# The front of a hybrid decoder layer by token halves, with short-convolution units and output weights moved in the mixer

## The chip, the cores and the metric

The kernel is one program that runs on all 8 cores of one Trainium2 chip, each core on its own sequence (2048 prompt tokens of width 1024) and on 16 of the 128 sample tokens. Nothing is exchanged between cores. The metric is the device time in microseconds (us) of the slowest core. TensorE is PE here, VectorE is DVE, ScalarE is ACT, GpSimd is POOL, and SP is the engine that only issues DMAs and waits.

## What is computed

```python
def hybrid_mixer(u, st_ssm, st_ssd_conv, st_sc_conv, w_in, ssd_conv_w, ssd_conv_b,
                 ssd_dt_bias, ssd_a_log, ssd_d, ssd_norm_w, sc_conv_w, w_out):
    proj = u @ w_in
    z, xbc, dt_raw, g_b, g_c, h = jnp.split(proj, SPLITS, axis=-1)
    xbc, new_ssd_conv = causal_dwconv(xbc, st_ssd_conv, ssd_conv_w, ssd_conv_b)
    xbc = jax.nn.silu(xbc).astype(jnp.float32)
    xs, bs, cs = jnp.split(xbc, [D_SSD, D_SSD + SSD_GROUPS * SSD_STATE], axis=-1)
    ...
    dt = jax.nn.softplus(dt_raw.astype(jnp.float32) + ssd_dt_bias.astype(jnp.float32))
    a = -jnp.exp(ssd_a_log.astype(jnp.float32))
    ...
    y = y.reshape(bsz, l, D_SSD) * jax.nn.silu(z.astype(jnp.float32))
    ...
    sc, new_sc_conv = causal_dwconv(g_c * h, st_sc_conv, sc_conv_w)
    y_sc = g_b * sc
    out = jnp.concatenate([y_ssd, y_sc], axis=-1) @ w_out
    return out, new_ssm.astype(u.dtype), new_ssd_conv, new_sc_conv

def conv_ffn(u, st_ffn, w_ffn_in, ffn_conv_w, ffn_conv_b, w_down):
    gate, up = jnp.split(u @ w_ffn_in, [D_FF], axis=-1)
    gate, new_st = causal_dwconv(gate, st_ffn, ffn_conv_w, ffn_conv_b)
    return (jax.nn.silu(gate) * up) @ w_down, new_st

```

Around them, `x = x + hybrid_mixer(rms_norm(x))`, `x = x + conv_ffn(rms_norm(x))` and a last `rms_norm`. The state-space scan between the two computes h_t = exp(dt_t a) h_(t-1) + dt_t x_t B_t^T and y_t = C_t h_t per head in chunks of 128 tokens.

`causal_dwconv` is a depthwise convolution over the last 4 (xbc), 3 (short convolution) or 3 (FFN) tokens, and also returns its last input rows as new state. A sample token takes the same way with given states.

## The kernel before

Each engine runs a program of its own, written out by hand and executed in order. Instructions wait on semaphores. `gate` (L370) is a barrier of all five programs, and before it six such barriers cut the work into seven stages:

1. **Norm (0 to 65 us).** 17 tiles of 128 tokens (the last of 16 sample tokens) are loaded (SP, ring of 3 tiles `p1x`), squared and summed (ACT), turned into a reciprocal root (POOL), scaled (DVE), transposed (PE, L826) and copied to `xnT` (DVE). All constants and `raws_x`, `raws_s` are loaded ahead of the first tile.
2. **dt (65 to 89 us).** Projection of 16 columns, softplus on ACT, transposes to `dt_tok`.
3. **xbc (89 to 256 us).** 12 blocks of 128 features, each over all 2048 tokens: PE projects five token blocks (`project`, L814), ACT copies them to `p2raw` (two buffers), computes the first tap (`first_tap`), DVE adds three taps (`xbc_taps`, L1503), ACT takes the silu, PE transposes to tokens (`xbc_to_tokens`, L863), DVE copies the result to `x_tok` or `B_tok`. In PE's loop the projection of block `it` is ahead of the transposes of block `it - 3`, and in ACT's loop the copies of block `it` are ahead of the first tap of `it - 1` and the silu of `it - 2`. The sample rows follow: DVE's taps over `raws_x`, three copies to the one buffer `p2sx`, each sent out by SP before the next.
4. **Mixer (256 to 656 us).** 18 rounds. Round r treats chunk r and r - 1 of the state-space scan, and with them some of the 32 units of the short convolution (8 feature blocks by 4 token blocks; a unit is three projections `gc`, `h`, `gb` on PE, a copy and a first tap on ACT, and on DVE two products and two taps). `UNITS_IN` (L391) says how many units a round has. The weights of a feature block come through the ring `wrb` of five tiles, loaded by POOL. `w_out` for the state-space half is loaded as float32 into `wo_f` (two buffers, SP, L533) and scaled by ACT (`out_weights`, L1338), the other half `wo_b` by two DMAs of POOL (L749) in round 16. The last two columns of each block of the short convolution go out straight from `u` (SP, L524), in SP's program ahead of `wo_f`. At the end PE transposes the final state, ACT copies it to `t1`, SP sends it out.
5. **Output projection (656 to 806 us)**, with residual, norm, transposes and the sample tokens' scan (`sample_state`, states of 8 MB in and out). SP issues the scratch copies `scr_*`, three state tiles, `x_in(1)`, `x_in(2)`, `c_nffn`, then the four reads `dec_q` to `C_q`.
6. **FFN (806 to 1176 us)** and 7. **down projection and final norm (1176 to 1392 us)**.

Of the kernel before, what the change touches and what calls it, by code (L numbers as in the profile page):

```python
# [12 lines left out]
T = 2048  # L13
# [87 lines left out]
class Sbuf:  # L101
# [3 lines left out]
    def __init__(self, nc):  # L105
# [10 lines left out]
        def ring(name, n, shape, dt):  # L116
            return [put(name + "abcdefgh"[j], shape, dt) for j in range(n)]
# [23 lines left out]
        self.ycat_s = put("ycat_s", [128, 8, NS], BF16)  # L141
        at_xn = top["at"]
# [140 lines left out]
class Psum:  # L283


    def __init__(self, nc):
# [4 lines left out]
        self.p1T = phase(("p1Ta", 512), ("p1Tb", 512))  # L291
        *self.p2b, self.p2T = phase(*[("p2b" + "abcdef"[j], 512) for j in range(6)], ("p2T", 1024))
# [9 lines left out]
class Sems:  # L302
# [3 lines left out]
    def __init__(self, nc):  # L306
# [9 lines left out]
        self.l_const, self.v_const, self.a_ca = sem("l_const"), sem("v_const"), sem("a_ca")  # L316
# [28 lines left out]
        self.p_smp, self.a_smp, self.d_scp = sem("p_smp"), sem("a_smp"), sem("d_scp")  # L345
        self.d_wof, self.a_wo, self.d_wob = ring("d_wof", 2), sem("a_wo"), sem("d_wob")
# [19 lines left out]
        self.d_wd, self.d_y = sem("d_wd"), ring("d_y", 2)  # L366
        self.p_p6b, self.v_p6y, self.a_p6sq, self.l_p6r, self.v_p6o = sem("p_p6b"), sem("v_p6y"), sem("a_p6sq"), sem("l_p6r"), sem("v_p6o")
# [9 lines left out]
def p2_place(m, nb):  # L377
    return 6 + 5 * m + max(0, m - 1) + nb


def p2_place_st(m):
    return 6 + 5 * (m + 1) + m + (5 if m + 1 < 12 else 0)


def p2_place_sx(q):
    return 6 + 72 + q
# [4 lines left out]
UNITS_IN = [2, 2, 1] * 5 + [2, 2, 3]  # L391
# [98 lines left out]
def sync_program(e, d, b, s):  # L490

    for o, i in ((b.c_nssd, d.nssd_f), (b.c_d, d.d_h), (b.c_alog, d.alog_bc), (b.c_dtb, d.dtb), (b.c_cwx, d.cw_xbc),
                 (b.c_cbx, d.cb_xbc), (b.c_cws, d.cw_sc), (b.c_cwf, d.cw_ffn), (b.c_cbf, d.cb_ffn)):
        e.dma_start(out=o[:], in_=i).then_inc(s.d_const, 16)
    for o, i in ((b.raws_x, d.st_xbc_f), (b.raws_s, d.st_sc_f)):
        e.dma_start(out=o[:], in_=i).then_inc(s.d_raws, 16)
# [3 lines left out]
    e.dma_start(out=b.c_nmix[:], in_=d.nmix_bc).then_inc(s.d_norm, 16)  # L500

    for i in range(NT):
        if i >= 3:
            e.wait_ge(s.v_p1n, i - 2)
        e.dma_start(out=b.p1x[i % 3][0:rows(i), :], in_=d.x_rows(i)).then_inc(s.d_x[i % 3], 16)
# [3 lines left out]
    gate(e, s, 2)  # L509
    for m in range(12):  # L510
        e.wait_ge(s.a_p2b, p2_place_st(m) + 1)
        e.dma_start(out=d.xbc_p[:, m * 128:(m + 1) * 128], in_=b.p2st[m % 2][:]).then_inc(s.d_p2st[m % 2], 16)
    for q in range(3):
        e.wait_ge(s.a_p2b, p2_place_sx(q) + 1)
        e.dma_start(out=d.xbc_s[:, 2, q * 512:(q + 1) * 512], in_=b.p2sx[:]).then_inc(s.d_p2sx, 16)
# [55 lines left out]
    for i in range(3):  # L571
        state_in(i)
# [1371 lines left out]
```

## Time and profile before

| | us |
|---|---|
| median of 3 runs | 1401.49 (1399.28 to 1428.62) |
| profiled execution, time | 1393.35 |
| its span on the slowest core (core 5) | 1392.2 (cores 1382.3 to 1392.2) |
| PE / DVE / ACT / POOL busy, share of the span | 77% / 52% / 38% / 19% |
| mean granted clock of PE | 0.922 of 2.4 GHz |

The busy share says how long an engine had an instruction, not whether the instruction was needed at that moment. Six stages follow each other behind barriers, so a change is read in its stage: from the last wait that ends there. Durations below are of the profiled execution.

### The profile page before, as it was taken

To read this page: it belongs to the slowest core of one execution; us is meant where nothing else is said; L and a number is where in the kernel's file an instruction comes from. 1 tells how busy PE (TensorE), PEld (TensorE's weight loads), DVE (VectorE), ACT (ScalarE), POOL (GpSimd) and SP (SyncE) were. 2 spreads that over 40 slices of the span, in tenths; PEclk is the share of its full clock that TensorE was granted. 3 is DMA by queue.
4 is the path that set the end of the run, shared out by engine and by line. 5 is a ranking of instruction groups with operands and counts; after the bars stand their busy time and mean duration, and the time that the engine had idled before them with its cause. 6 is when DMAs were issued, how large, how long until landed. Compare 5 with 4: busy or idle time off the path is not lost.

```text
span 1392.2 us, 17679 instructions; the slowest of 8 cores (1382.3 to 1392.2 us)
## 1 busy us (share of the span) xinstructions
PE 1067.3 (77%) x5937; PEld 502.7 (36%) x5937; DVE 726.6 (52%) x702; ACT 533.0 (38%) x757; POOL 268.1 (19%) x308
## 2 busy tenths in 40 slices
PE   1358774488797988871799969989999893099996
PEld 1223332243343434330344434444444441044442
DVE  3604777487877878740599614454444543022222
ACT  2335554366566565623123325434444341000111
POOL 2201000134434443400366210000000000000000
PEclk9979998699999999995899989999999997599998
DMA  6415100230120112065699432222222212822232
GB/s 166 127 31 91 24 8 1 41 16 9 24 16 9 23 24 17 8 73 149 200 324 318 143 63 31 39 31 36 34 34 36 31 24 50 152 77 105 98 114 80
DMA packets 37896, 100.06 MB, mean 72 GB/s; under 512 B 7712, under 2 KB 9728, under 8 KB 36880
## 3 DMA queue, kind: packets, MB, share of 16 engines
q0 software_dynamic: 13392, 30.97, 15.6%
q1 hardware_dynamic: 24416, 67.95, 15.5%
q8 instruction: 51, 0.84, 0.3%
q14 instruction: 37, 0.30, 0.1%
HBM read 103.39 MB, written 26.92 MB: 94 GB/s over the span
## 4 chain that ended last, share of the span: by engine, by line
PE 52%; DVE 14%; DMA 11%; ACT 9%; issue 8%; POOL 2%; SPq 2%; ACTq 1%; DVEq 0%; POOLq 0%
DVE p2acca L1503 3%; DVE p2accb L1503 3%; PE p5ua L814 3%; PE p5ub L814 3%; PE p5uc L814 3%; PE p5gb L814 3%; PE p5gd L814 3%; PE p5ga L814 3%; PE p5ud L814 3%; DMA wd<-w_down_t 3%; PE p5gc L814 3%; PE p6ba L1175 3%; PE Ra L814 2%; PE p6bd L1175 2%; PE p6bc L1175 2%
## 5 line engine op out<-in xcount | busy, mean ns | idle before, releaser
L1503 DVE SCALAR_TENSOR_TENSOR p5acca<-p5rawa,c_cwf,p5acca 128x2048 f32<-128x2048 f32 x22 | 51.7, 2351 | 113.0 <-ACT p5acca L1182 111.5
L1503 DVE SCALAR_TENSOR_TENSOR p5accb<-p5rawb,c_cwf,p5accb 128x2048 f32<-128x2048 f32 x22 | 51.7, 2351 | 83.1 <-ACT p5accb L1182 82.0
L1175 PE MATMUL p6ba<-wd,hff 128*128 128x512 bf16 (+1 forms) x198 | 45.7, 388 | 48.7 <-DMA wd<-w_down_t 48.7
L1503 DVE SCALAR_TENSOR_TENSOR p2acca<-p2rawa,c_cwx,p2acca 128x2048 f32<-128x2048 f32 x18 | 42.3, 2351 | 42.3 <-ACT p2acca L1182 41.0
L1182 ACT ACTIVATE p6ja<-p6ya 128x1024 bf16<-128x1024 f32 (+1 forms) x9 | 9.5, 1057 | 125.4 <-DVE p6ya L1500 125.4
L1182 ACT ACT_TABLE_LOAD x36 | 46.2, 1283 | 19.6 <-DMA c_cbf<-cb_ffn 7.7
L1503 DVE SCALAR_TENSOR_TENSOR p2accb<-p2rawb,c_cwx,p2accb 128x2048 f32<-128x2048 f32 x18 | 42.3, 2350 | 18.5 <-ACT p2accb L1182 17.3
L708 POOL TENSOR_TENSOR xdd<-x_tok,dec_all 128x1024 bf16<-128x1024 bf16 x16 | 34.9, 2183 | 67.7 <-DVE x_tok L1497 67.7
L1503 DVE SCALAR_TENSOR_TENSOR acca<-u,c_cws,acca 128x512 f32<-128x512 f32 x32 | 46.1, 1439 | 2.9 <-ACT acca L1182 1.0
L695 POOL TENSOR_TENSOR tD<-x_tok,c_d 128x1024 bf16<-128x1024 bf16 x16 | 30.4, 1900 | 85.6 <-PE Y L985 83.2
L1175 PEld LDWEIGHTS p6ba<-wd,hff 128*128 128x128 bf16 (+1 forms) x198 | 19.4, 99 | 73.6 <-issue 51.3
L1503 DVE SCALAR_TENSOR_TENSOR accb<-u,c_cws,accb 128x512 f32<-128x512 f32 x32 | 43.7, 1366 | 2.7 <-ACT accb L1182 1.0
L1175 PE MATMUL p6bb<-wd,hff 128*128 128x512 bf16 (+1 forms) x198 | 44.2, 379 | 0.0
L1175 PE MATMUL p6bd<-wd,hff 128*128 128x512 bf16 x176 | 39.3, 379 | 0.0
L1175 PE MATMUL p6bc<-wd,hff 128*128 128x512 bf16 x176 | 39.3, 379 | 0.0
L1500 DVE TENSOR_TENSOR p6ya<-p6ba,p6xa 128x512 f32<-128x512 f32 x3 | 2.1, 691 | 65.6 <-PE p6ba L1175 55.9
L1182 ACT ACTIVATE p6jb<-p6yb 128x1024 bf16<-128x1024 f32 x8 | 8.5, 1057 | 70.6 <-DVE p6yb L1500 70.6
L762 POOL TENSOR_TENSOR oba<-dtx_q,B_q 128x1024 f32<-128x1024 f32 x8 | 17.6, 2198 | 83.2 <-DMA C_q<-scr_C 76.7
L1055 PE MATMUL p4sa<-ident_f,xs_T 128*16 128x128 f32 x8 | 2.0, 406 | 36.7 <-SPq L372 36.7
L1182 ACT ACTIVATE yn<-t 128x512 bf16<-128x512 f32 x32 | 19.9, 622 | 23.9 <-DVE t L1497 23.9
L702 POOL TENSOR_TENSOR hT<-hT,dec_all 128x1024 f32<-128x1024 f32 x15 | 28.7, 1912 | 0.1
L814 PE MATMUL p5ga<-xn2T,wrca 128*128 128x512 bf16 (+1 forms) x96 | 22.8, 382 | 6.5 <-DMA wrca<-w_ffn_t 6.5
(613 smaller groups left out, 2596.3 us busy)
## 6 DMA issues: line engine op xcount, KB each, us to landing
wd<-w_down_t POOLq DMA_DIRECT2D x5, 1024.0 KB, 24.3
ssm_s<-oba SPq DMA_DIRECT2D x8, 512.0 KB, 5.8
ssm_s<-obb SPq DMA_DIRECT2D x8, 512.0 KB, 5.5
y_p<-p6oa SPq DMA_DIRECT2D x8, 512.0 KB, 2.9
y_p<-p6ob SPq DMA_DIRECT2D x8, 512.0 KB, 2.9
p1xa<-xp SPq DMA_DIRECT2D x6, 512.0 KB, 4.4
p4xa<-xp SPq DMA_DIRECT2D x6, 512.0 KB, 6.5
x_d<-p4ya SPq DMA_DIRECT2D x6, 512.0 KB, 3.4
```

Of the source, the lines that this page charges most:

```text
L695: e.tensor_tensor(out=heads(b.tD[:]), in0=heads(b.x_tok[:, c, :]), in1=b.c_d[:].unsqueeze(2).to_broadcast([128, 16, 64]), op=ALU.mult).the ...
L702: e.tensor_tensor(out=heads(b.hT[:]), in0=heads(b.hT[:]), in1=per_head(c, 1), op=ALU.mult).then_inc(s.l_hT, 1)
L708: e.tensor_tensor(out=heads(b.xdd[:]), in0=heads(b.x_tok[:, c, :]), in1=per_head(c, 0), op=ALU.mult).then_inc(s.l_xdd, 1)
L762: e.tensor_tensor(out=b.ob[i % 2][:].rearrange("p (r n) -> p r n", r=8), in0=bc3(b.dtx_q[:, i * 8:i * 8 + 8], 8, 128), in1=b.B_q[:].unsque ...
L814: last = e.matmul(out[0:cols, 0:n], lhsT=w[:, k, 0:cols], rhs=src[:, k, c0:c0 + n], start=(k == 0), stop=(k == 7))
L1055: last = e.transpose(ps.p4s[q % 2][0:NS, j * 128:j * 128 + cols], src, b.ident_f[0:cols, 0:cols])
L1175: last = e.matmul(bank[0:n, :], lhsT=b.hff[:, k, c0:c0 + n], rhs=b.wd[:, k, hf * 512:(hf + 1) * 512], start=(k == 0), stop=(k == NFT - 1))
L1182: e.activation(out=out, in_=in_, func=func, **kw).then_inc(sem, 1)
L1500: e.tensor_tensor(out=out, in0=in0, in1=in1, op=ALU.add).then_inc(sem, 1)
L1503: e.scalar_tensor_tensor(out=out, in0=in0, scalar=scalar, in1=in1, op0=ALU.mult, op1=op1).then_inc(sem, 1)
```

## The change

The first three stages become one, with four barriers left in all. The tokens are treated in two halves of 1024. Twelve feature blocks by two halves make 24 units k. `x` tiles have four buffers and are loaded ahead of the constants, and the twelve weight tiles have a buffer each and are loaded from the start. The first eight tiles are normed ahead of unit 0, the other nine one by one inside the iterations k = 0 to 9. For a unit, PE projects 1024 columns into one of three pairs of banks, ACT copies them to `raw` (three buffers) in one instruction, computes the first tap, later the silu and the copy to `x_tok` or `B_tok` (DVE's before). POOL carries the three columns at the seam and keeps the last ones, which SP writes to `xbc_p` by twelve DMAs of scattered elements. The dt projection is inside iteration 12, its softplus after iteration 26, the sample columns are projected once after unit 23.

In the mixer, rounds 0 to 15 have 2 and 1 units in turn, round 16 has three, round 17 five. The two last columns of a block are copied to `stp` by DVE, and SP sends all of them at the end. SP starts the loads of `wo_f` (four buffers) as soon as the scan is over, ACT scales six of the eight inside round 17, and the state's transposes and its copy are inside round 17 too. `wo_b` is loaded by halves in rounds 16 and 17. In the output projection SP issues the reads `dec_q` to `C_q` ahead of `x_in(2)` and the state tiles. Later stages change only the names of semaphores.

```diff
-UNITS_IN = [2, 2, 1] * 5 + [2, 2, 3]
...
+UNITS_IN = [2, 1, 2, 1, 2, 1, 2, 1, 2, 1, 2, 1, 2, 1, 2, 1, 3, 5]
 UNITS = [list(range(sum(UNITS_IN[:r]), sum(UNITS_IN[:r + 1]))) for r in range(NCH + 2)]
...
+    def x_in1(i):
+        if i >= 4:
+            e.wait_ge(s.v_p1n, i - 3)
+        e.dma_start(out=b.p1x[i % 4][0:rows(i), :], in_=d.x_rows(i)).then_inc(s.d_p1x[i % 4], 16)
+
+    x_in1(0)
+    e.dma_start(out=b.c_nmix[:], in_=d.nmix_bc).then_inc(s.d_norm, 16)
+    for i in range(1, 8):
+        x_in1(i)
...
+    for i in range(8, NT):
+        x_in1(i)
...
     for k in range(8):
-        if k >= 2:
-            e.wait_ge(s.a_wo, k - 1)
-        e.dma_start(out=b.wo_f[k % 2][:], in_=d.w_out_t[:, k, :]).then_inc(s.d_wof[k % 2], 16)
-    e.wait_ge(s.a_fin, 1)
-    e.dma_start(out=d.ssm_p.rearrange("(j q) n -> q j n", q=128),
-                in_=b.t1[:].rearrange("p (j n) -> p j n", j=8)).then_inc(s.d_fin, 16)
+        if k == 4:
+            e.wait_ge(s.a_fin, 1)
+            e.dma_start(out=d.ssm_p.rearrange("(j q) n -> q j n", q=128),
+                        in_=b.t1[:].rearrange("p (j n) -> p j n", j=8)).then_inc(s.d_fin, 16)
+        if k >= 4:
+            e.wait_ge(s.a_wo, k - 3)
+        e.dma_start(out=b.wo_f[k % 4][:], in_=d.w_out_t[:, k, :]).then_inc(s.d_wof[k % 4], 16)
+    e.wait_ge(s.v_stp, 8)
+    for m in range(8):
+        e.dma_start(out=d.sc_p[:, m * 128:(m + 1) * 128].rearrange("r p -> p r"), in_=b.stp[:, m, :],
+                    allow_slow_non_contiguous=True).then_inc(s.d_scp, 16)
...
     x_in(0)
+    e.dma_start(out=b.c_nffn[:], in_=d.nffn_bc).then_inc(s.d_norm, 16)
+    x_in(1)
...
-    for i in range(3):
-        state_in(i)
-    x_in(1)
-    x_in(2)
-    e.dma_start(out=b.c_nffn[:], in_=d.nffn_bc).then_inc(s.d_norm, 16)
     e.wait_ge(s.d_scr, 16 * 6)
     for o, i in ((b.dec_q, d.scr_dec), (b.dtx_q, d.scr_dtx), (b.B_q, d.scr_B), (b.C_q, d.scr_C)):
         e.dma_start(out=o[:], in_=i.rearrange("b (q r) -> (b q) r", q=8)).then_inc(s.d_q, 16)
...
+    def load_x_tile(m):
+        if m >= 4:
+            e.wait_ge(s.d_w[m % 4], 16 * (m // 4))
+        e.dma_start(out=b.wra[m][:], in_=d.w_in_t[m]).then_inc(s.d_w[m % 4], 16)
...
+    for m in range(4):
+        load_x_tile(m)
+    for j in range(3):
+        e.memset(b.raw[j][:, 0:3], 0.0).then_inc(s.l_head, 1)
+    for i in range(8):
+        rstd1(i)
+        load_x_tile(4 + i)
+    e.dma_start(out=b.wdt[:], in_=d.w_dt).then_inc(s.d_wdt, 16)
...
-        if r == NCH:
-
-            e.wait_ge(s.p_cb, NCH)
+        if r >= NCH:
+
+            if r == NCH:
+                e.wait_ge(s.p_cb, NCH)
             e.wait_ge(s.p_y2, 2 * (NCH - 1))
-            for q in range(2):
-                e.dma_start(out=b.wo_b[:, 4 * q:4 * q + 4, :], in_=d.w_out_t[:, 8 + 4 * q:12 + 4 * q, :]).then_inc(s.d_wob, 16)
-    gate(e, s, 4)
...
+    def project_unit(k):
+        half, m = divmod(k, 12)
+        out = pair("unit", k)
+        if k < 12:
+            e.wait_ge(s.d_w[m % 4], 16 * (m // 4 + 1))
+        for nb in range(2):
+            e.wait_ge(s.v_xnT, half * 8 + 4 * nb + 4)
+            c0 = half * 1024 + nb * 512
+            for kk in range(8):
+                last = e.matmul(out[:, nb * 512:(nb + 1) * 512], lhsT=b.wra[m][:, kk, :], rhs=b.xnT[:, kk, c0:c0 + 512],
+                                start=(kk == 0), stop=(kk == 7))
+        last.then_inc(s.p_raw, 1)
...
+    def unit_to_tokens(k):
+        half, m = divmod(k, 12)
+        if m >= 10:
+            return
+        pv = turn("x", k)[:].bitcast(BF16)
+        src = b.xacc[k % 3][:].bitcast(BF16)[:, 0:1024] if m < 8 else b.BT[:, m - 8, half * 1024:(half + 1) * 1024]
+        e.wait_ge(s.a_sil, k + 1)
+        for c in range(8):
+            last = e.transpose(pv[:, c * 128:(c + 1) * 128], src[:, c * 128:(c + 1) * 128], b.ident_b[:])
+        last.then_inc(s.p_xT, 1)
+
...
+    for k in range(27):
+        if k >= 3:
+            unit_to_tokens(k - 3)
+        if 1 <= k < 10:
+            normed_to_features1(7 + k)
+        if k == 12:
+            for q in range(3):
+                project_dt(q)
+        if k < 24:
+            project_unit(k)
+        if k == 23:
+            project_samples()
...
+    def raw_unit(k):
+        e.wait_ge(s.p_raw, k + 1)
+        if k >= 3:
+            e.wait_ge(s.v_xtap, 3 * (k - 2))
+            e.wait_ge(s.l_tail, k - 2)
+        act(b.raw[k % 3][:, 3:1027], ps.PJ[front_pair("unit", k) % 3][:], AF.Copy, s.a_raw)
...
+    def first_tap_unit(k):
+        m = k % 12
+        e.wait_ge(s.a_raw, k + 1)
+        e.wait_ge(s.l_head, min(k + 1, 3) if k < 12 else k - 8)
+        if k >= 3:
+            e.wait_ge(s.a_sil, k - 2)
+            if (k - 3) % 12 < 8:
+                e.wait_ge(s.p_xT, FRONT_X.index(k - 3) + 1)
+        act(b.xacc[k % 3][:], b.raw[k % 3][:, 0:1024], AF.Identity, s.a_xtap, bias=b.c_cbx[:, m:m + 1], scale=b.c_cwx[:, m, 0:1])
+
...
+    for i in range(8):
+        square1(i)
+    for k in range(27):
+        if k == 0:
+            e.wait_ge(s.d_const, 16 * 9)
+        if k == 12:
+            for q in range(3):
+                dt_rows(q)
+        if k < 24:
+            raw_unit(k)
+        if k >= 3:
+            unit_tokens(k - 3)
+        if k < 9:
+            square1(8 + k)
+        if k < 24:
+            first_tap_unit(k)
+        if 2 <= k < 26:
+            silu_unit(k - 2)
+
...
-        for k in ks[2:]:
+        for n, k in enumerate(ks[2:]):
             gate_c(k)
             first_tap(k)
-    for k in range(8):
+            if r == NCH + 1:
+                if n == 0:
+                    e.wait_ge(s.p_fin, 1)
+                    e.wait_ge(s.a_yn, 2 * NCH)
+                    act(b.t1[:], ps.SG[:], AF.Copy, s.a_fin)
+                out_weights(2 * n)
+                out_weights(2 * n + 1)
+    for k in range(2 * len(UNITS[NCH + 1][2:]), 8):
         out_weights(k)
...
+    def taps_unit(k):
+        m, acc = k % 12, b.xacc[k % 3]
+        e.wait_ge(s.a_xtap, k + 1)
+        for j in range(1, 4):
+            if j >= 2:
+                e.wait_ge(s.v_xtap, 3 * k + j - 1)
+            scaled(acc[:], b.raw[k % 3][:, j:j + 1024], b.c_cwx[:, m, j:j + 1], acc[:], ALU.add, s.v_xtap)
...
+    def last_columns(k):
+
+        if k % 4 == 3:
+            e.wait_ge(s.v_h, k + 1)
+            e.tensor_copy(b.stp[:, k // 4, :], b.u[:, 1024:1026]).then_inc(s.v_stp, 1)
```

## Rows read from the trace of the kernel before

**Rows 1.** Stretches: length, busy (instructions) of PE, PEld, DVE, ACT, POOL; clock, DMA share, GB/s

```profile
20.00:62.00 42.00, 15.17 (x120) 11.62 (x120) 29.03 (x31) 18.04 (x32) 14.65 (x33) 1.00 0.56 166
...
112.00:160.00 48.00, 37.84 (x225) 18.13 (x223) 31.61 (x15) 25.22 (x33) 4.00 (x8) 0.93 0.35 61
```

**Rows 2.** The chain that ended last: start us, us, what

```profile
8.74 9.52 DMA p1xa<-xp
...
181.57 1.98 ACT p2acca L1182
183.64 2.36 DVE p2acca L1503
...
193.20 1.98 ACT p2accb L1182
...
622.88 9.88 DMA wo_fb<-w_out_t
...
669.38 7.67 DMA C_q<-scr_C
```

**Rows 3.** Timeline, eighth norm tile: start, us, engine, line, op, tiles [idle before]

```profile
39.84 1.01 PE L826 MATMUL p1Tb<-ident_b,p1nb 128*128 128x128 bf16 x8 [1.88 <-DVE p1nb L1503]
```

**Rows 4.** Timeline of PE and ACT where the xbc stage ends and the mixer begins

```profile
232.19 1.87 PE L863 MATMUL p2T<-ident_b,BT 128*128 128x128 bf16 x16 [8.88 <-ACT BT L1182]
233.85 0.42 PE L854 MATMUL p2bf<-ident_f,p2rawb 128*3 128x128 f32 x1
...
249.57 0.57 ACT L1182 ACTIVATE p2sx<-p2ba 16x512 f32<-16x512 f32 x1
...
256.86 1.19 PE L885 MATMUL SG<-da_tok,lst_f 128*128 128x256 f32 x2 [20.77 <-SPq L372]
```

**Rows 5.** ACT by shape: out<-in, elements, count, busy us, mean ns, idle before

```profile
L1182 ACT ACTIVATE p2acca<-p2rawa,c_cbx,c_cwx 128x2048 f32<-128x2048 f32 x6 | 12.7, 2119 | 0.0
...
L1182 ACT ACTIVATE x_tok<-Ra 128x1024 bf16<-128x1024 bf16 x6 | 6.0, 1008 | 0.0
```

**Rows 6.** PE timeline of xbc: blocks of eight matmuls and sixteen transposes

```profile
95.17 3.57 PE L814 MATMUL p2ba<-xnT,wraa 128*128 128x512 bf16 x8 [7.23 <-DMA wraa<-w_in_t]
98.53 1.96 PE L814 MATMUL p2bb<-xnT,wraa 128*128 128x512 bf16 x8
...
122.06 3.12 PE L814 MATMUL p2bf<-xnT,wrad 128*128 128x512 bf16 x8 [3.48 <-ACT p2rawa L1182]
...
154.11 1.05 PE L863 MATMUL p2T<-ident_b,p2acca 128*128 128x128 bf16 x16
...
168.55 1.89 PE L814 MATMUL p2bf<-xnT,wrad 128*128 128x512 bf16 x8 [3.35 <-ACT p2rawa L1182]
170.28 1.89 PE L814 MATMUL p2ba<-xnT,wrad 128*128 128x512 bf16 x8
```

**Rows 7.** The stretch of the first block of rows 6, columns as in rows 1

```profile
95.00:98.60 3.60, 3.43 (x9) 1.27 (x10) 0.00 (x0) 0.00 (x0) 0.00 (x0) 0.50 1.03 184
```

**Rows 8.** Timeline of the dt stage: first and last of its chain

```profile
77.58 1.92 ACT L1182 ACTIVATE sp_a<-dtT 16x2064 f32<-16x2064 f32 x1
...
88.04 0.39 ACT L1182 ACTIVATE dt_tok<-p2bf 128x256 f32<-128x256 f32 x1 [4.51 <-PE p2bf L837]
```

**Rows 9.** DVE timeline: scores of three successive mixer rounds, first instruction after the barrier

```profile
466.87 0.41 DVE L1497 TENSOR_TENSOR CBm<-Rb,tri_f 128x256 bf16<-128x256 f32 x1
488.10 0.41 DVE L1497 TENSOR_TENSOR CBm<-Ra,tri_f 128x256 bf16<-128x256 f32 x1
507.22 0.42 DVE L1497 TENSOR_TENSOR CBm<-Rd,tri_f 128x256 bf16<-128x256 f32 x1 [0.49 <-PE Rd L936]
...
656.16 0.29 DVE L1497 TENSOR_TENSOR raws_s<-ssc 128x128 f32<-128x128 f32 x1 [36.20 <-SPq L372]
```

**Rows 10.** Timeline of SP's queue at the end of the mixer

```profile
615.39 0.37 SPq L524 DMA_DIRECT2D sc_p<-u  x1
615.95 6.88 SPq L533 DMA_DIRECT2D wo_fa<-w_out_t  x1
```

More of the change, by code:

```diff
@@ L815, in project, with turn @@
         last.then_inc(sem, 1)
-    e.wait_ge(s.v_const, 1)
-    for i in range(NT):
+    def turn(what, n):
+        at = FRONT_AT[what, n]
+        if at >= 2:
+            was, m = FRONT_TURNS[at - 2]
+            if was == "n":
+                e.wait_ge(s.v_xnT, m + 1)
+            elif was == "x":
+                e.wait_ge(s.a_xtok, FRONT_X.index(m) + 1)
+            elif was == "dt":
+                e.wait_ge(s.a_dt, 4)
+            else:
+                e.wait_ge(s.a_sx, m + 1)
+        return front_bank(ps, (what, n))
@@ new lines, in unit_to_tokens, with project_dt @@
+    def unit_to_tokens(k):
[8 more added lines that the diff above has]
+        last.then_inc(s.p_xT, 1)
+    def project_dt(q):
+        out = pair("dt", q)
+        if q == 0:
+            e.wait_ge(s.d_wdt, 16)
+        if q == 2:
+            e.wait_ge(s.v_xnT, NT)
+        for nb in range(2 if q < 2 else 1):
+            c0, n = (q * 1024 + nb * 512, 512) if q < 2 else (T, NS)
+            for kk in range(8):
+                last = e.matmul(out[0:16, nb * 512:nb * 512 + n], lhsT=b.wdt[:, kk, :], rhs=b.xnT[:, kk, c0:c0 + n],
+                                start=(kk == 0), stop=(kk == 7))
+        last.then_inc(s.p_dt, 1)
@@ L835, in tensor_program @@
+    bank = turn("dt", 0)
     e.wait_ge(s.v_dt, 1)
     for c in range(NCH):
[L837 to L849 removed]
@@ L866, in tensor_program @@
-    for it in range(15):
-        if it < 12:
-            xbc(it)
-        if 0 <= it - 3 < 10:
-            xbc_to_tokens(it - 3)
-        if 0 <= it - 1 < 12:
-            xbc_state(it - 1)
+        last = e.transpose(bank[:, c * 16:(c + 1) * 16], b.dtT[0:16, c * 128:(c + 1) * 128], b.ident_f[0:16, 0:16])
+    last.then_inc(s.p_dt, 1)
     for q in range(3):
-        bank = p2_bank(p2_place_sx(q))
-        e.wait_ge(s.a_p2b, p2_place(11, 4) + 1)
+        bank = turn("sx", q)
+        e.wait_ge(s.a_xsm, 1)
@@ L1035, in tensor_program @@
             gate_b(ks[1] - 1)
+        if r == NCH + 1:
+            e.wait_ge(s.v_hT, 2 * NCH)
+            e.wait_ge(s.a_exp, 2 * NCH)
+            for j in range(8):
+                last = e.transpose(ps.SG[:, j * 128:(j + 1) * 128], b.hT[:, j * 128:(j + 1) * 128], b.ident_f[:])
+            last.then_inc(s.p_fin, 1)
         for k in ks[2:]:
@@ L1041, in tensor_program @@
     gate_b(31)
[L1042 to L1047 removed]
+    gate(e, s, 2)
     def to_tokens(q, tiles, cols):
@@ L1246, in xbc_silu @@
[L1246 to L1263 removed]
+    e.wait_ge(s.p_xsm, 1)
```

499 lines of the change are left out of this document (228 added, 271 removed).

## Prediction

> **What bounds the kernel now.** I read the table by stretches first. In the norm stage (20 to 62 us) no engine is busy for more than 70% of the time and DMA has a share of 0.56. In the xbc stage (112 to 160) PE is busy for 79% and DVE for 66%: neither is the bound, something alternates [rows 1]. The chain of waits says what. In the norm stage the first tile's load is issued at 8.74 and lands 9.5 us later. In the xbc stage a block follows the last after 193.20 - 181.57 = 11.6 us, and within it come ACT's first tap (1.98), three DVE taps (2.36 each), then ACT's four copies for the next block: ACT and DVE take turns, and PE fits into it. After the mixer the chain runs through the loads of `wo_f` (one of 9.88) and, in the output projection, through the reads behind `C_q` (7.67) [rows 2]. The later stages are not touched.
>
> **The front, start.** The first `x` tile's load is now the first issue of SP, up to 7.7 us earlier than at 8.74 [rows 2]. The eighth tile's transposes end at 40.85 [rows 3], so at 33 if nothing else changed. But 11 weight tiles of the same bytes now load beside the tiles. In 42 us at a share of 0.56 some 15 tiles came [rows 1], 1.6 us of DMA each: 11 more are 17 us. Bounds: 33 (all in free DMA time) and 50 (all in series). With about nine tiles and eleven weight tiles the DMA has 31 us of work after a first latency of some us, so I take 39. The fourth `x` buffer helps inside these bounds. The constants follow `x` tile 7 and land before they are needed.
>
> **The front, units.** Here the order of the two programs decides. PE in iteration k: transposes of unit k - 3, transposes of norm tile 7 + k (k up to 9), projection of unit k. ACT in iteration k: copy of unit k, copy of k - 3 to tokens, square (k up to 8), first tap of k, silu of k - 2. The transposes of unit k - 3 wait for its silu, which is the last instruction of ACT's iteration k - 1, and the projection is queued behind them. ACT's iteration k begins with the copy that waits for this projection. So PE and ACT take turns, and three banks or buffers don't help. That PE holds work back behind a waiting transpose is seen at the end of the xbc stage: it waits 8.88 us for the silu of `BT`, and only then does the small transpose of `p2raw` at 233.85 run, whose data was long there [rows 4]. Before, the projection stood ahead of the transposes.
>
> ACT's share of a turn: two copies of 1024 at 1.0; the first tap half of 2.12 (2048) and a fixed part, so 1.2; the silu like a copy [rows 5]. With 0.1 of overlap at each border that is 3.95, and with a square (like a copy) 5.0. PE's share: a block of eight matmuls in a run takes 1.73 to the next (168.55 to 170.28), the last 1.89: 3.6; eight transposes, half of 1.05: 0.5 [rows 6]. Two handovers between the engines: 0.3, an estimate after the 0.08 between the end of ACT's tap (181.57 + 1.98) and DVE's start at 183.64 [rows 2], and as much again for PE. In every turn PE has been idle for 4.2 to 5.3 us. After idle the first two blocks take 3.57 + 1.96 instead of 3.62, so 1.9 more [rows 6], and the granted clock there is 0.50, which is 1.2 GHz [rows 7]. After an idle time of 3.48 a block took 3.12, after one of 3.35 it took 1.89 [rows 6]: so it is not sure. As the idle time is longer here I let each restart pay. (The 1.00 of the norm stage [rows 1] can't be used: its eight transposes take 1.01, as long as sixteen in rows 6.)
>
> The Trainium skill, "TensorE: Matmul & The Clock Gate", section "HAM oscillation — how this bites in real kernels", has a rule against this change: a loop in which TensorE works in short bursts and waits between them falls back to the low clock in each wait and starts every burst slowly. By that rule all 21 restarts pay, 21 x 1.9 = 40 us; by the two rows, of which one paid, it would be 20 us and the forecast 1411.
>
> A turn is then 3.95 + 0.3 + 0.5 + 3.6 + 1.9 = 10.2, and with square and norm transposes 5.0 + 0.3 + 1.0 + 3.6 + 1.9 = 11.8. From the copy of unit 0 to that of unit 23: k = 1 to 3, 33 (the norm tile's way over POOL and DVE is as long as the missing transposes); 4 to 9, 6 x 11.8 = 71; 10 and 11, 20.5; 12 with the dt projection of 4 x 1.73 + 0.4, 17.5; 13 and 14, where there is nothing to transpose and ACT runs alone, 7; 15, 9.3; 16 to 23, 82. Sum 240. The copy of unit 0 starts at 39 + 5.5 = 44.5 (its projection is at the low clock), that of unit 23 at 285.
>
> **The front, tail.** Copy, tap: 3.0. Three DVE taps of 1024, 1.38 each with the wait between (half of 2.36 and the fixed part): 4.15; silu 1.0: 293. Softplus, transposes and copy of dt, which were behind the norm stage and are now behind the last unit: 77.58 to 88.43, 10.9 [rows 8]. The three `p2sx` copies, each waiting for the store before, to PE's first matmul of the mixer: 249.57 to 256.86, 7.3 [rows 4]. End 311 against 256.9: **54 us more**. The twelve scattered stores of `xbc_p` are issued during softplus and cost nothing; without that cover 12 x 0.46, 5.5. DVE's norm work (the scaling of 1024, 1.3, and a copy) and POOL's `head` and `tail` lie in the turns.
>
> **The mixer.** A round with two units takes 21.2, with one 19.1 [rows 9]. Rounds 0 to 15 lose three units: -5. Rounds 16 and 17 have three more, at three blocks of 1.73: +15.6. Together +10.5. ACT's extra work in round 17 (two scalings a unit, each like a first tap of 1024, 1.2, with the unit's own copy and tap some 3.7) fits into 5.2; if a scaling waited for its load, it would hold the next `gcb` copy and through it PE. `last_columns` adds 8 tiny copies beside DVE's idle time.
>
> **Behind the mixer.** Between DVE's last product and the next stage are 36.2 us [rows 9]. SP reaches the first `wo_f` only at 615.95, behind `sc_p` of the last unit, and is held there for 6.9 us, with `wo_b` under way [rows 10]. Now four loads are under way some 25 us before the end, and the state is out. Left is SP's `sc_p` at the end: eight issues at 0.37 and 0.1 between, 3.7, and a landing of up to 2. Gap 5.2: **-31**. In the output projection the reads up to `C_q` stand ahead of 2 MB of other loads: 3 instead of 7.67 [rows 2], and the states start later by that much less; I take -4, bounds 0 and -6.
>
> **Sum.** 54 + 10.5 - 31 - 4 = +29.5. The profiled execution took 1393.35, so 1422.9. The median shown is 8.1 above that execution: **1431**. A measurement of this kernel tells about 2%, 28 us, from no change.
>
> **Rivals.**
> A, *PE runs ahead of ACT* (0.07): the turns don't form, and the busiest engine sets the pace. DVE needs 4.15 a unit and about 2 for each of nine norm tiles: 118 from the first copy, 26 of tail, front 189, -68, and with -24.5 from the rest 1309. For it speaks that neither PE nor ACT is full; it decides where a unit's silu is done before the next projection's turn. Against it stands PE's order and rows 4.
> B, *the clock stays up* (0.14): no restart pays, -40: 1391, no change. For it the block at 168.55 [rows 6], against it the longer idle time.
> C, *the clock is low for the whole turn* (0.08): the second block too takes 3.57, 21 x 1.7 = 36 more: 1467.
> D, *ACT is held by the output weights* (0.05): the loads share DMA with `wo_b`, as now where one takes 9.88 [rows 2]; 15 us of the 31 come back: 1446.
>
> **How the numbers follow.** The forecast has 0.66, with its own range from 1412 to 1452 (start 33 to 50; handovers 0.1 to 0.3 in 21 turns, 4 us; some restarts free). The range of 8 in 10 is 1402 to 1462: beyond it lie A, most of B, C and the edges. Slower by over 2% (above 1429.5): 0.59, from a bit more than half of the forecast, lifted by the small costs that a sum like this leaves out, with C and D. Within 2%: 0.33. Faster: 0.08.
>
> **What would show it.** Each step: the copies of `raw` by ACT follow each other every 10 to 12 us, each waiting for PE, and PE's transposes of `xacc` wait for ACT's silu; PE's projections take over 5 us instead of 3.6, with dips of the granted clock all through the front; the first `raw` copy near 44, the mixer's first matmul near 311; the time from DVE's last product in the mixer to the next stage near 5, and no wait of ACT for `wo_f`. Wrong would make it a front with PE and ACT busy together (A), or turns of 8 us (B).

## The result and the profile after

The changed kernel takes 1479.7 us (median of four runs, 1478.5 to 1486.2), the kernel before 1401.0 beside it: a ratio of 1.058, 95% interval 1.054 to 1.062, so 79 us slower. The forecast was 1431, the range 1402 to 1462: the direction was right, the size was not. The profiled execution has a span of 1478.8 (core 1), 86.6 us more than the 1392.2 before. Rows of after below are of core 1, rows of before of core 5, unless said otherwise. In some runs the cores of one die show a lower granted clock and take longer; the ratios leave these runs out.

Page after: head, granted clock, DMA busy in tenths, and queue of SP:

```profile
span 1478.8 us, 17824 instructions; the slowest of 8 cores (1462.2 to 1478.8 us)
...
PEclk9877888757999998999789998999999999589998
DMA  9311200292101101105559943212222220832322
...
q1 hardware_dynamic: 29144, 67.95, 18.1%
```

DMA is at least 90% busy in the ninth slice (296 to 333 us), where the page's row for bandwidth has 1 GB/s. SP's queue moves the same 67.95 MB as before, in 29144 packets instead of 24416.

Table by stretches, columns as in [rows 1]: front, its tail, mixer.

```profile
43.00:285.00 242.00, 142.18 (x654) 64.06 (x655) 104.11 (x87) 97.52 (x107) 15.29 (x57) 0.82 0.12 26
285.00:342.00 57.00, 7.64 (x117) 5.73 (x115) 9.59 (x15) 17.90 (x19) 0.33 (x2) 0.54 0.91 2
342.00:723.00 381.00, 317.00 (x1820) 145.88 (x1819) 273.79 (x312) 214.93 (x307) 136.64 (x105) 0.92 0.21 35
```

Timelines of ACT and PE in the front: the copies of unit 0, of two units that follow each other with PE's work between, and of unit 23:

```profile
42.91 1.02 ACT L1271 ACTIVATE rawa<-PJa 128x1024 f32<-128x1024 f32 x1 [8.84 <-PE PJa L905]
...
203.20 1.02 ACT L1271 ACTIVATE rawa<-PJa 128x1024 f32<-128x1024 f32 x1 [6.10 <-PE PJa L905]
...
207.35 0.61 PE L917 MATMUL FTa<-ident_b,xaccb 128*128 128x128 bf16 x8 [4.36 <-ACT xaccb L1271]
207.79 5.30 PE L905 MATMUL PJb<-xnT,wrae 128*128 128x512 bf16 x16
...
213.30 1.02 ACT L1271 ACTIVATE rawb<-PJb 128x1024 f32<-128x1024 f32 x1 [6.10 <-PE PJb L905]
...
284.82 1.02 ACT L1271 ACTIVATE rawc<-PJc 128x1024 f32<-128x1024 f32 x1 [6.10 <-PE PJc L905]
```

This is the turn that was forecast: PE waits 4.36 us for ACT's silu, the projection of 16 matmuls then takes 5.30, ACT waits 6.10 for it, and a unit comes every 10.1 us (10.4 to 13.1 with a norm tile in the turn). Unit 23 is copied at 284.8 (forecast 285).

Timeline behind unit 23, up to the mixer's first matmul:

```profile
286.23 11.32 SPq L533 DMA_DIRECT2D xbc_p<-tails  x12
...
306.53 33.42 SPq L537 DMA_DIRECT2D xbc_s<-p2sx  x3
336.65 0.59 ACT L1271 ACTIVATE p2sx<-FTb 16x512 f32<-16x512 f32 x1 [30.18 <-DMA xbc_s<-p2sx]
...
341.65 1.19 PE L973 MATMUL SG<-da_tok,lst_f 128*128 128x256 f32 x2 [33.84 <-SPq L371]
```

The chain of waits there and behind the mixer (start, length, DMA), and DVE's first instruction of the next stage:

```profile
306.53 30.03 DMA xbc_s<-p2sx
...
725.40 22.15 DMA sc_p<-stp
```

```profile
747.87 0.29 DVE L1594 TENSOR_TENSOR raws_s<-ssc 128x128 f32<-128x128 f32 x1 [25.32 <-SPq L371]
```

A store lands when its data has arrived; the times here run from its issue. The first store of `p2sx` lands after 30.03 us, behind the twelve scattered stores of `xbc_p`. The same form of store, `sc_p`, lands after 22.15 us at the mixer's end. Core 1 is among the worst of the eight in both: over the eight cores, from the first issue of `xbc_p` to the landing of the `p2sx` store behind it are 43 to 51 us, from the first issue of `sc_p` to its last landing 14 to 26, and DVE's gap behind the mixer is 13.7 to 25.3.

The 86.6 us of the two profiled spans by stretches, against [rows 4, 9]:

| stretch | forecast | measured |
|---|---|---|
| to the mixer's first matmul | +54 | 341.65 - 256.86 = +84.8 |
| mixer, to DVE's last product | +10.5 | (747.87 - 25.32 - 341.65) - (656.16 - 36.20 - 256.86) = 380.9 - 363.1 = +17.8 |
| gap behind it | -31 (5.2) | 25.32 - 36.20 = -10.9 |
| prelude of the output projection | -4 | from the stage's first matmul to the matmuls on `p4bc` that go on: (780.99 - 747.78) - (693.56 - 656.06) = -4.3 |

Sum +87.4; the stages behind it take 0.8 us less.

### The profile page after: what moved, and what is told of

Same layout as the page of the kernel before. It is cut to its first block, busy times and chain, and to the rows that moved or that the text cites. A ratio compares the mean times of both kernels' runs of the same rounds, so it can differ in the third digit from the quotient of the medians.

```text
span 1478.8 us, 17824 instructions; the slowest of 8 cores (1462.2 to 1478.8 us)
## 1 busy us (share of the span) xinstructions
PE 1100.3 (74%) x5925; PEld 510.6 (35%) x5925; DVE 716.5 (48%) x736; ACT 551.4 (37%) x753; POOL 270.6 (18%) x345
## 3 DMA queue, kind: packets, MB, share of 16 engines
q1 hardware_dynamic: 29144, 67.95, 18.1%
## 4 chain that ended last, share of the span: by engine, by line
PE 49%; DMA 15%; issue 11%; DVE 10%; ACT 10%; POOL 3%; SPq 2%; ACTq 0%; DVEq 0%; POOLq 0%
PE p5ua L857 3%; PE p5ub L857 3%; PE p5uc L857 3%; PE p5gb L857 3%; PE p5gd L857 3%; PE p5ga L857 3%; PE p5ud L857 3%; DMA wd<-w_down_t 3%; PE p5gc L857 2%; PE PJb L905 2%; PE PJa L905 2%; PE PJc L905 2%; DMA xbc_s<-p2sx 2%; ACT L1271 2%; PE Rb L857 2%
## 5 line engine op out<-in xcount | busy, mean ns | idle before, releaser
L1271 ACT ACT_TABLE_LOAD x37 | 47.5, 1283 | 21.2 <-DMA p1xa<-xp 6.4
L1600 DVE SCALAR_TENSOR_TENSOR xacca<-rawa,c_cwx,xacca 128x1024 f32<-128x1024 f32 x24 | 30.8, 1283 | 33.7 <-ACT xacca L1271 32.0
L1600 DVE SCALAR_TENSOR_TENSOR xaccc<-rawc,c_cwx,xaccc 128x1024 f32<-128x1024 f32 x24 | 30.8, 1283 | 26.2 <-ACT xaccc L1271 24.2
L1600 DVE SCALAR_TENSOR_TENSOR xaccb<-rawb,c_cwx,xaccb 128x1024 f32<-128x1024 f32 x24 | 30.8, 1282 | 26.1 <-ACT xaccb L1271 24.5
L1600 DVE SCALAR_TENSOR_TENSOR accb<-u,c_cws,accb 128x512 f32<-128x512 f32 x32 | 40.3, 1259 | 2.7 <-ACT accb L1271 1.0
## 6 DMA issues: line engine op xcount, KB each, us to landing
wd<-w_down_t POOLq DMA_DIRECT2D x5, 1024.0 KB, 25.3
```

Source lines behind the costliest of these rows:

```text
L1271: e.activation(out=out, in_=in_, func=func, **kw).then_inc(sem, 1)
L1600: e.scalar_tensor_tensor(out=out, in0=in0, scalar=scalar, in1=in1, op0=ALU.mult, op1=op1).then_inc(sem, 1)
```

## Experiments

Numbers of an experiment are of core 1 unless said otherwise, and ratios are to the kernel before. "Mixer" is from its first matmul to DVE's last product, "gap" from there to DVE's next stage.

**The order on TensorE**

```diff
     for k in range(27):
-        if k >= 3:
-            unit_to_tokens(k - 3)
-        if 1 <= k < 10:
-            normed_to_features1(7 + k)
         if k == 12:
...
         if k == 23:
             project_samples()
+        if k >= 3:
+            unit_to_tokens(k - 3)
+        if 1 <= k < 10:
+            normed_to_features1(7 + k)
```

> The changed kernel with one edit: TensorE issues the projection of unit k ahead of the transposes of unit k - 3 and of norm tile 7 + k, instead of behind them. Theory (the turns of TensorE and ScalarE come from TensorE's order alone): the turn of 10.1 us is gone, ScalarE (four instructions, 4.0 us), VectorE (4.06 and its waits) and TensorE (3.6 + 0.6 warm) run beside each other at some 4.6 us a unit and 6.5 with a norm tile; unit 23 is copied near 43 + 9 x 6.5 + 15 x 4.6 = 170 instead of 285, granted clock in the front above 0.9, 115 us less in all, about 1365. Rival 1 (the handovers between three engines and the three buffers set the pace, not the order): 7 to 8 us a unit, 50 to 70 us less. Rival 2 (TensorE's work moves the wait elsewhere, the token copies now wait for the projection): within 10 us of the changed kernel's 1480.

Ratio 0.968 (0.960 to 0.975); the runs behind it took 1344 to 1361 us. Timelines of PE, ACT and DVE in the front, and its stretch from the first copy to the last:

```profile
41.10 1.02 ACT L1271 ACTIVATE rawa<-PJa 128x1024 f32<-128x1024 f32 x1 [8.14 <-PE PJa L905]
...
126.10 0.61 PE L917 MATMUL FTb<-ident_b,xacca 128*128 128x128 bf16 x8 [0.31 <-ACT xacca L1271]
126.54 3.62 PE L905 MATMUL PJb<-xnT,wrae 128*128 128x512 bf16 x16
130.15 0.61 PE L917 MATMUL FTa<-ident_b,xaccb 128*128 128x128 bf16 x8
...
126.30 4.06 DVE L1600 SCALAR_TENSOR_TENSOR xaccc<-rawc,c_cwx,xaccc 128x1024 f32<-128x1024 f32 x3
130.28 4.06 DVE L1600 SCALAR_TENSOR_TENSOR xacca<-rawa,c_cwx,xacca 128x1024 f32<-128x1024 f32 x3
...
159.95 1.02 ACT L1271 ACTIVATE rawc<-PJc 128x1024 f32<-128x1024 f32 x1 [0.32 <-PE PJc L905]
...
42.00:160.00 118.00, 101.90 (x637) 49.74 (x636) 100.67 (x85) 97.19 (x107) 33.51 (x57) 1.00 0.22 52
```

Two calls moved down in a loop bring the ratio from 1.058 to 0.968, some 126 us. A projection takes 3.62 us, and a unit some 4.2 (6.4 with a norm tile). The copy of unit 23 is at 160 instead of 285. This is the front of rival A of the prediction, made real: it put 118 us from the first copy to the last, and they are 159.95 - 41.1 = 118.9. It let DVE alone set the pace; here PE, DVE and ACT are all busy for 97 to 102 of the 118 us.

**Twelve stores as one**

```diff
-        e.dma_start(out=d.xbc_p[:, m * 128:(m + 1) * 128].rearrange("r p -> p r"), in_=b.tails[:, m, :],
...
+    e.dma_start(out=d.xbc_p.rearrange("r (m p) -> m r p", m=12), in_=b.tst[:]).then_inc(s.d_scp, 16)
...
+    for r in range(3):
+        last = e.transpose(bank[0:12, r * 128:(r + 1) * 128], b.tails[:, :, r], b.ident_f[:])
...
+    act(b.tst[:], front_bank(ps, ("tl", 0))[0:12, 0:384].rearrange("m (r p) -> m r p", r=3), AF.Copy, s.a_dt)
```

> The changed kernel with one edit: the last columns for xbc_p go through three transposes and one ScalarE copy into rows of 128 elements and leave in one DMA of 36 rows of 512 bytes, instead of twelve DMAs of 384 elements of 4 bytes. Theory (the stores of p2sx stand in the queue behind 4608 elements of 4 bytes): the landing of the first p2sx store falls from 30.0 us to about 2, the mixer's first matmul from 341.7 to about 313, 28 us less in all, about 1452. Rival (a store of p2sx is slow for another reason, its own or what else the DMA engines move): 0 to 5 us less, one of the stores still takes over 15 us.

Ratio 1.047 (1.040 to 1.054). Timeline where the front ends:

```profile
307.07 0.40 SPq L534 DMA_DIRECT2D xbc_p<-tst  x1
...
308.17 4.97 SPq L537 DMA_DIRECT2D xbc_s<-p2sx  x3
...
314.84 1.19 PE L980 MATMUL SG<-da_tok,lst_f 128*128 128x256 f32 x2 [5.47 <-SPq L372]
```

All three stores of `p2sx` now land after 1.6 us, and the mixer starts 26.8 us earlier. The profiled span is 29 us shorter. The ratio fell by only 0.010, some 15 us, as its runs spread from 1451 to 1469. So the place is shown, and the full worth in the median is not; the runs of the next kernel lie closer together and show more.

**The same bytes in runs of 12**

```diff
-        e.dma_start(out=d.xbc_p[:, m * 128:(m + 1) * 128].rearrange("r p -> p r"), in_=b.tails[:, m, :],
+        e.dma_start(out=d.xbc_p.rearrange("r p -> (r p)").rearrange("(p r) -> p r", r=3)[m * 128:(m + 1) * 128, :],
+                    in_=b.tails[:, m, :]).then_inc(s.d_scp, 16)
```

> The changed kernel with one edit: the same twelve DMAs with the same bytes write xbc_p feature by feature, in 1536 runs of 12 bytes instead of 4608 of 4, so that what stands there is the transposed order. Theory (the cost goes by the number of runs): a third of the 4-byte elements' time is left, the longest landing of a p2sx store falls from 30 to under 5, the mixer starts near 316, 24 us less, about 1456. Rival (it goes by the number of DMAs or by bytes): landing and mixer start as in the changed kernel.

This kernel leaves `xbc_p` in transposed order, so it answers a question and can't replace the other. Landing of the twelve stores:

```profile
DMA to landing us min/median/max: 3.9/5.7/7.4
```

Ratio 1.035 (1.032 to 1.038), 0.023 or some 31 us less than the changed kernel; mixer from 314.7, every landing of a `p2sx` store 1.6 us. The first of the twelve is issued at 287.7 and the last at 294.3, so all have landed within 14 us, where 4608 elements and the `p2sx` store behind them took 50.3. Twelve DMAs and the same bytes, but a third of the separate runs in DRAM: here the price goes by the runs.

**The same stores later**

```diff
     e.wait_ge(s.l_tail, 24)
+    gate(e, s, 1)
     for m in range(12):
         e.dma_start(out=d.xbc_p[:, m * 128:(m + 1) * 128].rearrange("r p -> p r"), in_=b.tails[:, m, :],
...
-    gate(e, s, 1)
```

> The changed kernel with one edit: the same twelve stores of 4-byte elements for xbc_p, issued by SyncE behind the stage's barrier (their source is kept in a buffer of its own), so that they drain beside the first rounds of the mixer. Theory (what costs is their place, the form costs nothing under cover): as with the stores in rows, 28 us less, about 1452, and the mixer as long as before the edit (381). Rival (they cost the same DMA time wherever they are, and weight tiles or other work of the mixer wait for it): 15 us or less of gain, with a wait for weights in the mixer's first 40 us.

Ratio 1.056 (1.050 to 1.061): nothing is won. Waits of the mixer's first 100 us (engine, line, released by; total, times, longest):

```profile
PE Ra L856 <- DMA wrba<-w_in_t: 12.5, 1, 12.5
...
PE Rb L856 <- DMA wrbb<-w_in_t: 5.2, 1, 5.2
```

The front ends at 313.7 as hoped, but the mixer takes 402 us: its first five weight tiles are issued in the same moment, and PE waits 12.5 us for the first one and 5.2 for the second, where the kernel with one store waits 2.8 and not at all. The rival had it: moved, the stores meet something else.

The next kernel has one more line ahead of that loop, `e.wait_ge(s.p_cb, 2)`, which holds the stores back until the scores of two rounds are done:

> As the kernel with the twelve xbc_p stores behind the stage's barrier, but SyncE issues them only when the score products of two rounds are done, some 40 us later, when the mixer's first five weight tiles have landed. Theory (4608 small elements hold the DMA engines for some 50 us wherever they stand, and cost time only where a load or a store is due behind them): the front ends near 314 as there, the mixer keeps its 380 us instead of 402, and 28 us less than the changed kernel are left, near 1450. Rival (the later weight tiles, due every third round, wait as the first did, or the stores slow the engines' own work): the mixer takes 390 or more and the time stays above 1460.

Ratio 1.047 (1.043 to 1.052). The wait for the first weight tile is 2.5 us, as with one store, and the next wait is 0.27, but the mixer takes 389 us, where the kernel with one store has 381. Its waits from 340 to 372 us, while the stores are issued:

```profile
DVE CBm L1594 <- remote: 6.2, 1, 6.2
ACT x_tok L1271 <- remote: 5.2, 1, 5.2
```

Neither theory holds whole. From the scores of round 1 to those of round 3 the mixer is 8.4 us longer (6.6 + 1.8), and two engines wait there for something that the profile calls "remote" and ties to no instruction. Queue of instructions, here over 362 to 368 us and in the kernel with one store over 340 to 372 (packets, MB, share of 16 engines):

```profile
q8 instruction: 1, 0.02, 8.4%
...
q8 instruction: 1, 0.02, 0.2%
```

By these shares one packet held a DMA engine for 0.084 x 6 x 16 = 8.1 us here and for 0.002 x 32 x 16 = 1.0 us there, an estimate. So engines that wait for their own instructions are one candidate; no run tests it, and the cause stays open.

**`sc_p` spread over the mixer**

```diff
+    for m in range(6):
+        short_state(m)
     e.wait_ge(s.p_seg, 2 * NCH)
...
-    for m in range(8):
+    for m in range(6, 8):
+        short_state(m)
```

> The changed kernel with one edit: six of the eight stores of sc_p are issued during the mixer, each when its columns are ready, and only those of m = 6 and 7 stand at its end (512 elements of 4 bytes instead of 2048). Theory (the landing of 22 us goes by the number of small elements that are queued): a quarter of it is left, some 6 us, and the gap behind VectorE's last product falls from 25.3 to about 8: 17 us less, about 1463. Rival (a fixed latency of such a store, or the wait for ssm_p and the weights behind it): the gap stays over 20, gain under 5.

Ratio 1.045 (1.041 to 1.049). The gap is 9.7 us (before this edit 25.3; over the eight cores 6.6 to 9.7 against 13.7 to 25.3). The mixer takes 382.6 against 380.9, so six stores in it cost 2 us at most. The last store, issued 5.7 us behind the one before it, on core 6 (chain of waits; DVE's next stage):

```profile
720.51 9.12 DMA sc_p<-stp
```

```profile
729.93 0.29 DVE L1599 TENSOR_TENSOR raws_s<-ssc 128x128 f32<-128x128 f32 x1 [8.78 <-SPq L371]
```

Its 256 elements still take 9.12 us (7.0 to 10.0 over the cores). The trace of the kernel before had this price too, in rows that the prediction didn't read. Instructions of `sc_p`, before, core 1 (count, ns, first and last start; landing min, median, max):

```profile
L524 SPq DMA_DIRECT2D sc_p<-u x8: 372/372/406, 290.8 to 612.2; - x8
...
DMA to landing us min/median/max: 7.0/8.8/10.1
```

**The clock**

```diff
+        bank = front_bank(ps, ("x", k))
+        for _ in range(14):
+            e.matmul(bank[:], lhsT=b.ident_b[:], rhs=b.xnT[:, 0, 0:512], start=True, stop=True)
         e.wait_ge(s.a_sil, k + 1)
```

> The changed kernel with one edit: in each of the front's 20 turns with transposes TensorE first runs 14 more matmuls of 512 columns into the bank that the transposes will overwrite (3.1 us at 2.4 GHz), so that it works while it would wait for ScalarE's silu. They compute nothing that is used. Theory (each restart after the wait of 4.36 us pays for the low clock): the 16 matmuls of a projection take 3.5 instead of 5.3 us, a turn 8.3 instead of 10.1, unit 23 is copied near 250 instead of 285, granted clock in the front above 0.95, and 30 to 36 us less in all, about 1446, although TensorE does more work. Rival 1 (the clock falls whatever TensorE does there): projections stay at 5.3 and the fillers take 6 us, the turn 11.5 to 12, 25 to 35 us more. Rival 2 (5.3 us are not the clock but the weight loads or the banks): the turn stays at 10.1, no change.

Ratio 1.030 (1.026 to 1.035), 0.027 less than the changed kernel. PE's timeline of a turn:

```profile
211.32 3.18 PE L917 MATMUL FTb<-xnT,ident_b 128*128 128x512 bf16 x14
215.84 0.61 PE L920 MATMUL FTb<-ident_b,xaccb 128*128 128x128 bf16 x8 [1.34 <-ACT xaccb L1274]
216.28 3.62 PE L905 MATMUL PJb<-xnT,wrah 128*128 128x512 bf16 x16
```

280 matmuls of no use make the kernel faster: the projection falls from 5.30 to 3.62 us, the turn from 10.1 to 8.4, the copy of unit 23 from 284.8 to 254.1. The granted clock over 43 to 250 is 0.97. So 31 of the front's microseconds were the restarts at the low level. The term in the sum had 21 x 1.9 = 40; a projection gives back 5.30 - 3.62 = 1.7, which is 34 in 20 turns.

**The units of the mixer**

```diff
-UNITS_IN = [2, 1, 2, 1, 2, 1, 2, 1, 2, 1, 2, 1, 2, 1, 2, 1, 3, 5]
+UNITS_IN = [2, 2, 1] * 5 + [2, 2, 3]
```

> The changed kernel with one edit: the units of the short convolution are spread over the rounds of the mixer as before the change (2, 2, 1 repeated five times, then 2, 2, 3 instead of eight units in the last two rounds). Theory (the mixer's 17 us more come from the order of the units alone): the time from the mixer's first matmul to VectorE's last product falls from 380 to 363, 17 us less in all, about 1463, less what the output weights then take behind it: with one unit behind which to hide, ScalarE scales six of eight parts at the end, up to 7 x 1.2. Rival (the longer mixer comes from the four weight stages, the copies of the last columns or the lower clock): it stays above 375.

Ratio 1.046 (1.043 to 1.050). The mixer's first matmul, PE near its end, and DVE's next stage:

```profile
333.49 1.19 PE L973 MATMUL SG<-da_tok,lst_f 128*128 128x256 f32 x2 [24.93 <-SPq L371]
...
683.87 3.28 PE L857 MATMUL Rd<-xnT,wrbd 128*128 128x512 bf16 x8 [4.90 <-DMA wrbd<-w_in_t]
...
719.05 0.29 DVE L1594 TENSOR_TENSOR raws_s<-ssc 128x128 f32<-128x128 f32 x1 [16.88 <-SPq L371]
```

The mixer falls from 380.9 to 719.05 - 16.88 - 333.49 = 368.7, not to 363. A weight tile comes late: it is issued 0.2 us behind the four early loads of `wo_f`, together with `wo_b`, and lands after 8.8 us, where the same tile took 5.0 before. The block behind the wait is slow too, and 4.90 and 3.28 - 1.89 are the missing 6 us. In the changed kernel no such wait is seen in the last rounds.

**Together**

> The changed kernel with three edits: TensorE's projection ahead of the transposes, xbc_p and sc_p each through transposes and one copy into rows of 128 elements, in one DMA. Theory (the three costs lie one behind another and add up): against the kernel with the order alone (1344 to 1361) the p2sx stores give back some 20 us in the front and the sc_p stores some 12 behind the mixer: 1315 to 1325, ratio to the kernel before about 0.94. Rival (the front's tail or the gap behind the mixer is held by something else as soon as the stores are short): 1335 or more.

The three edits (order, `xbc_p` and `sc_p` as one DMA each) give 1308 us, ratio 0.937 (0.934 to 0.940): some 88 us faster than the kernel before, and faster than the 1315 to 1325 that were expected. Head of the page, the mixer's first matmul and DVE at its end:

```profile
span 1303.7 us, 17716 instructions; the slowest of 8 cores (1294.8 to 1303.7 us)
```

```profile
192.26 1.19 PE L978 MATMUL SG<-da_tok,lst_f 128*128 128x256 f32 x2 [5.49 <-SPq L372]
...
574.21 0.29 DVE L1608 TENSOR_TENSOR raws_s<-ssc 128x128 f32<-128x128 f32 x1 [2.61 <-SPq L372]
```

The gap is 2.6 us: with the small stores out of the way it is below even the forecast of 5.2, which had 3.7 for eight issues in it, and the four weight stages are in time. The last kernel adds the old spread of units:

> The kernel with the order and the two block stores (1308), with the units of the mixer spread as before the change. Theory (fewer units at the end save 12 us of the mixer, as with that edit alone, and ScalarE's last scalings of the output weights, 8 to 10 us behind VectorE's last product there, take back what was hidden under the scattered stores of sc_p): 1298 to 1306. Rival 1 (both add up): 1296 or less. Rival 2 (the weights' loads and the wait for wrbd eat it all): 1308 or more.

1307 us, ratio 0.938 (0.936 to 0.940), the same as without it, and just above the range that was expected. DVE where the mixer ends there:

```profile
560.35 0.69 DVE L1608 TENSOR_TENSOR ycat_sc<-Rd,accb 128x512 bf16<-128x512 f32 x1
572.41 0.29 DVE L1608 TENSOR_TENSOR raws_s<-ssc 128x128 f32<-128x128 f32 x1 [11.37 <-SPq L372]
```

The mixer is 10.6 us shorter and the gap 8.8 longer: ACT's last scalings of `w_out`, and 3.2 us of waits for their loads, now stand behind DVE's last product, up to 570.4. Keeping units for the last two rounds pays for itself and no more.

## Why the prediction was right in direction and wrong in size

**Start and turns: right.** Copy of unit 0 at 42.9 (44.5), turn 10.1 (10.2), from the first copy to the last 241.9 (240), projections of 5.30 us behind the waits, with a granted clock of 0.82 over the front. The reordered kernel shows that PE's order causes the turns, the one with fillers that the clock is 31 us of them. The rule of "TensorE: Matmul & The Clock Gate" in the Trainium skill that the prediction weighed is borne out here by 5.30 against 3.62.

**The step that failed: "The twelve scattered stores of `xbc_p` are issued during softplus and cost nothing".** I priced their issue (12 x 0.46) and not their draining. From the first issue at 286.2 to the landing of the `p2sx` store at 336.6 are 50.3 us. Some 20 of them lie under softplus and the small transposes, and 30 stand on the path: the mixer starts 26.8 us earlier with one DMA, and as much with a third of the runs. The tail from the copy of unit 23 to the mixer is 56.8 us; without these stores it is 314.8 - 285.7 = 29, where I had 26.

**The same step again behind the mixer: "a landing of up to 2".** It was 22.15, so the gap was 25.3 instead of 5.2. Here [rows 10] show the issue of `sc_p` and not its landing, and the landing of 7.0 to 10.1 for one store of 256 elements, hidden under the mixer, was there to be read. With its median of 8.8 in place of the 2 the gap would have been some 7 us longer. How the price grows with the number was measured only afterwards: 8.8 us for 256 elements, 25.6 for 2048 (721.9 to 747.5) and 50.3 for 4608 on core 1. No single line holds for it, as 2048 elements took 14 to 26 us and 4608 took 43 to 51 over the eight cores of this one execution, and in the kernel with fillers 4608 took only 36.5 on core 1. What makes the cores differ is not shown. The Trainium skill, "DMA: Bandwidth & Descriptors", section "Rules for kernel authors", says that a non-contiguous last dimension becomes one descriptor per element and should be rearranged. The runs agree: contiguous runs of 12 bytes landed within 14 us, and behind 36 rows of 512 bytes the `p2sx` store landed after 1.6 us.

**The mixer: sign right, size off, 17.8 for 10.5.** The kernel with the old spread puts 12.2 on the units. Two rows bound the first fifteen rounds: scores of round 0 and round 15, before and after.

```profile
270.99 0.42 DVE L1497 TENSOR_TENSOR CBm<-Rc,tri_f 128x256 bf16<-128x256 f32 x1
...
568.50 0.42 DVE L1497 TENSOR_TENSOR CBm<-Rd,tri_f 128x256 bf16<-128x256 f32 x1 [1.14 <-PE Rd L936]
```

```profile
355.63 0.42 DVE L1594 TENSOR_TENSOR CBm<-Rc,tri_f 128x256 bf16<-128x256 f32 x1
...
653.99 0.41 DVE L1594 TENSOR_TENSOR CBm<-Rb,tri_f 128x256 bf16<-128x256 f32 x1
```

297.5 before, 298.4 after. Between these rows there are two units fewer (the third is in round 15), and they give back nothing, not two thirds of the 5 of "Rounds 0 to 15 lose three units" (by the 2.1 between the two rows of [rows 9], three units would even be 6). The 21.2 and 19.1 of [rows 9] were fair for the old order: from round 2 on its rounds take 21.0 on average with two units and 19.2 with one. In the new order they take 20.8 and 20.0, so a round with one unit saves 0.8 and not 1.9; why is not shown. These averages are of core 5 before and core 1 after. Of the 7.3 us too few that is 4.2. The other 3.1 are behind the scores of round 15 and were not taken apart.

**Prelude: right in size, -4.3 for -4, and in part by luck.** `C_q` now lands after 3.4 us (3 forecast) instead of 7.7, and is there 6.0 us earlier, counted from the stage's first matmul. But then DVE waits for the state tile `hqa`, which is issued behind it and lands after 8.0, so 2.4 us of it are left. The other 1.9 come between there and the matmuls on `p4bc`, where two DVE instructions took 2.8 and 2.7 us before and take 1.3 and 1.2 now, and one took 1.3 and takes 2.5; no term had them.

**The sum.** The stretches miss by 30.8 + 7.3 + 20.1 - 0.3 = 57.9 us, the forecast by 49. The difference is not insight: 0.8 came from the later stages, and the 8.1 that I added because the median before lay above the profiled execution did not come again, as here the two are 1479.7 and 1479.9.

**Rivals.** B (1391, the clock stays up) and C (low for the whole turn, 1467) are out by the turn of 10.1; C's time lay near the result for the wrong reason. D (ACT held by the output weights) is out: no wait of ACT for `wo_f` is seen. A is out for this kernel and right about the one with the other order, whose front is as long as A said; its 1309 for the whole was reached only with the small stores gone as well (1308). None of them, and nothing in the range, priced a store.

## What to carry to other kernels

Price a DMA by its landing, also where it is hidden now, and count its separate runs in DRAM; then ask which load or store is due behind it, at the old place and at every new one. In a program written out by hand for each engine, keep work that is ready ahead of work that waits: here two calls were worth some 126 us. Work moved to the end to hide something is only a gain if what it hides is longer than its own lengthening.

## What was not expected of the hardware

- Stores of 4-byte elements: on core 1 256 land after 8.8 us, 2048 after 25.6, 4608 after 50.3, at 1 to 2 GB/s with DMA 91% busy; on other cores and in other kernels the same numbers of elements took down to 13 and 36 us. A 32 KB store issued behind them landed after 30.03 us instead of 1.6. PE's wait for weights on POOL's queue grew as well, from 2.8 to 12.5 us, which speaks for DMA engines that are held and not one queue.
- While 4608 such elements drained inside the mixer, DVE and ACT had waits of 6.2 and 5.2 us on something "remote", with no load of the program behind them; with one store in place of the twelve, the same stretch has none.
- 280 useless matmuls in TensorE's waits took the ratio from 1.058 to 1.030, at a granted clock of 0.97 in the front instead of 0.82.
